# Expert units of a weight ring: one 2 MB transfer with 16 KB runs, or two 1 MB transfers with 8 KB runs

### What is the reference?

```python
D_MODEL, SEQ, DEPTH, N_EXPERTS, D_EXPERT = 1024, 256, 2, 32, 512

def hier_moe(h, wg, bg, we, be, w_gu, w_down):
    t = h.reshape(-1, D)
    ...
    # w: weight of each of the two chosen experts of a token, eid: their numbers
    gates = jnp.sum(jax.nn.one_hot(eid, N_EXPERTS, dtype=jnp.float32) * w[..., None], axis=1)

    def expert(acc, inp):
        wgu, wd, g = inp
        a, u = jnp.split(t @ wgu, 2, axis=-1)
        y = (jax.nn.silu(a) * u) @ wd
        return acc + g[:, None].astype(y.dtype) * y, None

    out, _ = lax.scan(expert, jnp.zeros_like(t), (w_gu, w_down, gates.T))
    return out.reshape(Bsz, S, D)
...
for layer in range(DEPTH):
    h = h + mixer(layer, h)          # HGRN2, then differential attention
    h = h + hier_moe(rmsnorm(h, ffn_norm_g[layer]), ...)
return rmsnorm(h, final_norm_g)
```

### Which lines change?

Each expert unit that goes to the ring is issued as two transfers, the first and the second 8 KB of each partition, both adding to the slot's semaphore; the counts waited for double. Units that were already issued as two halves of 1 MB for their own semaphores keep the first half whole, and their second half becomes two transfers of 512 KB with runs of 4 KB. The units for the spare slots and the projections are issued as before, and TensorE's waits stand where they stood.

```diff
--- before.py
+++ after.py
@@ -311,7 +311,7 @@
         ROT = [0, 0]
         BASE[0] = list(used)
         for u in range(3 * NE):
-            used[(u + ROT[0]) % NS] += u not in IN_SPARE
+            used[(u + ROT[0]) % NS] += 2 * (u not in IN_SPARE)
         B_UNITS = {}
         for name, s in (("k0", 6), ("q0", 7), ("k1", 8), ("q1", 0), ("v0", 1), ("v1", 2), ("o0", 7), ("o1", 8)):
             B_UNITS[name] = place(s)
@@ -358,7 +358,7 @@
             return (3 * (e % 3) + i + ROT[layer]) % NS
 
         def unit_count(layer, e, i, third):
-            return (third + BASE[layer][unit_slot(layer, e, i)] + (0 if 3 * e + i in IN_SPARE else 1)) * 16
+            return (2 * third + BASE[layer][unit_slot(layer, e, i)] + (0 if 3 * e + i in IN_SPARE else 2)) * 16
 
 
         GAIN_SLOT = unit_slot(1, NE - 3, 0)
@@ -406,7 +406,8 @@
 
             def expert_unit(l, e, j, i):
                 s = unit_slot(l, j, i)
-                sp.dma_start(ring[:, s, :].rearrange("p (e n) -> p e n", e=1), unit_source(l, e, i)).then_inc(landed[s], 16)
+                for c in (slice(0, 2048), slice(2048, 4096)):
+                    sp.dma_start(ring[:, s, c].rearrange("p (e n) -> p e n", e=1), unit_source(l, e, i)[:, :, c]).then_inc(landed[s], 16)
 
             def spare_unit(l, e, i):
                 sp.dma_start(spare[i - 1][:, :].rearrange("p (e n) -> p e n", e=1), unit_source(l, e, i)).then_inc(spare_landed[i - 1], 16)
@@ -422,10 +423,11 @@
                         expert_unit(l, e, e % 3, i)
                 freed = (ss.up_half, ss.up_done, ss.down_done)
                 s = unit_slot(l, 0, 0)
-                for part, given_up, arrived in ((0, (first_part, l + 1), refill_landed), (1, (freed[0], 1), landed[s])):
-                    c = slice(2048 * part, 2048 * (part + 1))
-                    sp.wait_ge(*given_up)
-                    sp.dma_start(ring[:, s, c], gu_v[l][:, 3, 0, c]).then_inc(arrived, 16)
+                sp.wait_ge(first_part, l + 1)
+                sp.dma_start(ring[:, s, 0:2048], gu_v[l][:, 3, 0, 0:2048]).then_inc(refill_landed, 16)
+                sp.wait_ge(freed[0], 1)
+                for c in (slice(2048, 3072), slice(3072, 4096)):
+                    sp.dma_start(ring[:, s, c], gu_v[l][:, 3, 0, c]).then_inc(landed[s], 16)
                 for i in range(1, 3):
                     sp.wait_ge(freed[i], 1)
                     expert_unit(l, 3, 0, i)
@@ -447,9 +449,9 @@
                         expert_unit(l, e, e % 3, i)
                 sp.wait_ge(freed[2], NE - 3)
                 s = unit_slot(l, (NE - 1) % 3, 2)
-                for half, arrived in ((0, part_landed), (1, landed[s])):
-                    sp.dma_start(rows(s)[:, 2 * half:2 * half + 2, :],
-                                 expert_w_down[l].rearrange("e (p c) n -> p e c n", p=P)[:, NE - 1, 2 * half:2 * half + 2, :]).then_inc(arrived, 16)
+                for c, arrived in ((slice(0, 2), part_landed), (slice(2, 3), landed[s]), (slice(3, 4), landed[s])):
+                    sp.dma_start(rows(s)[:, c, :],
+                                 expert_w_down[l].rearrange("e (p c) n -> p e c n", p=P)[:, NE - 1, c, :]).then_inc(arrived, 16)
                 if l == 1:
                     sp.wait_ge(ss.up_half, NE - 2)
                     sp.dma_start(GROW, final_norm_g.partition_broadcast(P)).then_inc(final_gain_landed, 16)
```

### What did one profiled run look like?

How to read it: one execution, slowest core, us unless ns; L and a number is a source line. 1 busy time by engine, 2 the same in 40 slices (tenths; PEclk the granted TensorE clock), 3 DMA queues, 4 the chain that set the end, 5 groups by cost and what they waited for, 6 DMA issues and landing times.

```text
span 1151.3 us, 23390 instructions
## 1 busy us (share of the span) xinstructions
PE 885.3 (77%) x10208; PEld 544.8 (47%) x10208; DVE 286.1 (25%) x620; ACT 235.5 (20%) x463; POOL 75.8 (7%) x141
## 2 busy tenths in 40 slices
PE   7999999866666666666779999996767666676665
PEld 7988865433233333333359886553333333333332
DVE  5764531111010110111166854211111110010101
ACT  5865321000000000000055642110000000000001
POOL 1112010000000000000010021000000000000000
PEclk9999999999898998989889999998889898898988
DMA  9864989999999999999994489999999999999996
GB/s 357 271 242 181 370 337 427 427 428 428 429 428 429 428 428 428 429 430 428 425 389 176 151 324 376 414 425 429 429 429 428 428 429 429 429 430 428 428 428 283
DMA packets 51214, 444.15 MB, mean 386 GB/s; under 512 B 8874, under 2 KB 9060, under 8 KB 26084
## 3 DMA queue, kind: packets, MB, share of 16 engines
q1 hardware_dynamic: 51056, 443.51, 93.0%
q10 hardware_dynamic: 116, 0.03, 0.0%
HBM read 442.48 MB, written 1.05 MB: 385 GB/s over the span
## 4 chain that ended last, share of the span: by engine, by line
DMA 62%; PE 33%; DVE 2%; issue 1%; ACT 1%; POOL 0%; SPq 0%; POOLq 0%; DVEq 0%
DMA ring<-in_expert_w_gu_dram 54%; PE PS L658 17%; DMA ring<-in_expert_w_down_dram 7%; PE PS L853 7%; PE PS L875 2%; PE PS L887 1%; PE PS L835 1%; PE PS L637 1%; PE PS L619 0%; PE PS L706 0%; PE PS L842 0%; PE PS L708 0%; DMA H<-in_x_dram 0%; PE PS L1030 0%; PE PS L710 0%
## 5 line engine op out<-in xcount | busy, mean ns | idle before, releaser
L853 PE MATMUL PS<-ring,WK 128*32 128x256 f32 x4032 | 296.0, 446 | 232.5 <-DMA ring<-in_expert_w_gu_dram 232.2
L853 PEld LDWEIGHTS PS<-ring,WK 128*32 128x32 f32 x4032 | 144.2, 125 | 371.9 <-DMA ring<-in_expert_w_gu_dram 195.8
L1735 DVE TENSOR_TENSOR WK<-WK,PS 128x128 f32<-128x128 f32 x64 | 18.4, 288 | 687.0 <-ACT WK L1345 687.0
L875 PE MATMUL PS<-ring,WK 128*32 128x256 f32 x1984 | 119.0, 379 | 2.7 <-DVE WK L1737 1.8
L1345 ACT ACTIVATE WK<-PS 128x128 f32<-128x128 f32 x64 | 17.7, 277 | 502.6 <-PE PS L853 502.5
L887 PE MATMUL PS<-WK 32*128 32x256 f32 x1024 | 93.4, 434 | 6.7 <-ACT WK L1349 1.0
L529 POOL TENSOR_TENSOR WK<-WK 128x256 f32<-128x256 f32 x64 | 39.2, 615 | 763.6 <-DVE WK L1728 745.4
L875 PEld LDWEIGHTS PS<-ring,WK 128*32 128x32 f32 x1984 | 62.7, 110 | 47.2 <-DMA ring<-in_expert_w_down_dram 8.2
L658 PE MATMUL PS<-WK_rounded,ring_rounded 128*128 128x256 f32 x304 | 73.1, 284 | 0.0
L1531 DVE TENSOR_TENSOR ring_rounded<-ring,ring_rounded 128x2048 fp32r<-128x2048 f32 x27 | 61.7, 2293 | 39.7 <-ACT ring_rounded L1212 39.5
L835 PE MATMUL PS<-XN,WK 128*32 128x256 f32 x1024 | 68.5, 385 | 0.9 <-DVE WK L1746 0.8
(11 more groups left out here) (259 smaller groups left out, 790.5 us busy)
## 6 DMA issues: line engine op xcount, KB each, us to landing
ring<-in_expert_w_gu_dram SPq DMA_DIRECT2D x124, 2048.0 KB, 40.7
ring<-in_expert_w_down_dram SPq DMA_DIRECT2D x60, 2048.0 KB, 40.3
ring<-in_a_w_in_dram SPq DMA_DIRECT2D x7, 2048.0 KB, 19.2
ring<-in_w_kv_dram SPq DMA_DIRECT2D x4, 2048.0 KB, 20.3
ring<-in_a_w_out_dram SPq DMA_DIRECT2D x2, 2048.0 KB, 14.7
spare<-in_expert_w_gu_dram SPq DMA_DIRECT2D x2, 2048.0 KB, 13.1
spare<-in_expert_w_down_dram SPq DMA_DIRECT2D x2, 2048.0 KB, 8.9
ring<-in_expert_w_gu_dram SPq DMA_DIRECT2D x4, 1024.0 KB, 7.9
```

The costliest lines, as they stand in the source:

```text
L853: last = mm(PS[CAP * q:CAP * (q + 1), B_GU, 0:2 * FL].rearrange("p (a f) -> p a f", a=2), xe[:, k % 2, k // 2, :], cw[:, :, q, :], start=( ...
L875: last = mm(PS[CAP * q:CAP * (q + 1), B_Y, 0:YL], HG[:, c * CAP:(c + 1) * CAP], w[:, c, q * YL:(q + 1) * YL], start=(c == 0), stop=(c == L ...
L1735: vt(HH, HS, PS[:, B_GU, FL:2 * FL], ALU.mult).then_inc(ss.multiplied, 1)
```

### How long did it take before?

| what | value |
|---|---|
| median of 3 runs | 1154.65 us (1153.04 to 1154.75) |
| the profiled execution's own time | 1153.26 us |
| span of the profiled execution | 1151.3 us |
| TensorE matmul busy | 885.3 us (77% of the span) |
| VectorE / ScalarE / GpSimd busy | 286.1 / 235.5 / 75.8 us |
| HBM read over the span | 442.48 MB, 385 GB/s |
| the weight queue (q1) | 51056 packets, 443.51 MB, 93.0% of 16 engines' span |
| chain that ended last | DMA 62%, PE 33% |

### What was predicted before the run?

The prediction took the weight stream to bound the expert stages. From the kernel before, 12 us for added packets gave 1167 us; raised to about 18 us for a possible per-transfer cost, it gave 1172 us, between 1155 and 1196.

### Faster or slower?

Run time went up by 1.2%.

The changed kernel took 1166.70 us (median of 4 runs, 1165.84 to 1168.90) against 1153.99 us for the kernel before on the same chip: 12.7 us more, a ratio of 1.0115 with a 95% interval of 1.0101 to 1.0129. The profiled execution took 1165.84 us, with a span of 1164.1 us.

The account below looks back on a forecast made before the run.

Parts of the forecast that it names:

- Where the kernel is bound: Expert stages: bound by the weight stream, saturated about 164 to 578 us in layer one, as long in two; about 828 us.
- That no wait gets shorter: Expert units: the change moves no byte and no wait, both halves are waited for together, so nothing can start earlier.
- The price of a packet: DMA engines, expert stream: fixed cost about 9 ns a packet; two 8 KB packets take 1.5% more than one of 16 KB.
- The step from 12 us to 18 us: Expert stages: slowdown taken as 2.2%, about 18 us, since the last unit's 1 MB halves showed 408 GB/s, suggesting a per-transfer cost.
- the packet law: Expert stream: fixed cost per packet plus cost per byte, giving 422 GB/s, 12 us over the two stages, 1167 us.
- That SyncE's second issue hides: SyncE in the expert stages: the second issue for each unit hides behind the queue.
- The way to the other side: Expert stream: no added packet cost below 16 KB, evener spread gains half a per cent, 1150 us; chance 0.06 for faster.

### Why was the prediction right, and where a term of it was off?

The main cause of the 12.7 us is a fixed time for each data packet on its DMA engine, about 9 ns by the rates, in a kernel whose expert stages are bound by the weight stream. The change turns packets of 16 KB into twice as many of 8 KB, and each added one lengthened the kernel by about 8.5 ns for its engine (12.7 us over 24064/16 packets). It is shown by a kernel with the old single transfer for each unit and its old semaphores, in which only the packets were made 8 KB: 1166.61 us, against 1166.70 us with the change and 1154.0 us before. The reverse, two transfers for each unit with 16 KB packets kept (even and odd partitions), took 1155.23 us. Whether the fixed time passes in the engine or in the memory behind it, no run tells apart.

- Where the kernel is bound: right. The last expert unit of the first layer landed 6.1 us later than before and that of the second 12.7 us later, so the whole loss lies in the two stages in which the stream is saturated. The stretch before them kept its rates.
- That no wait gets shorter, since both halves are waited for together: right. No part of the time came back.
- The price of a packet, about 9 ns from the 428 GB/s of 16 KB packets and the 387 GB/s of the projections' 2 KB packets: right. It gave 422 GB/s for 8 KB, and the trace has 422. It holds over a wide range: with 2 KB packets throughout the expert stream 387 GB/s and 1239.47 us, with 1 KB packets 348 GB/s and 1342.65 us. By the kernel's end an added packet costs 8.3 to 8.6 ns, a little less, which fits an estimate: 414 us of full stream at 428 GB/s carry about 84 of a layer's 94 ring units of 2 MB, and the others arrive before the stream is the limit. The Trainium skill (DMA: Bandwidth & Descriptors, Specifications) gives 512 B as the smallest transfer for line rate; for runs on a partition this case does not agree, since 1 KB packets lost 19% of the rate of 16 KB ones.
- The step from 12 us to 18 us: wrong. The forecast of 1172 us went up from the packet law's 1167 us, because a stretch of 5 us with the last unit's 1 MB halves read 408 GB/s, as if each transfer had a price too. The added transfers cost 0.3 to 2.9 us together, not 6: with packets of 8 KB, 1 MB transfers and 2 MB transfers both ran at 422 GB/s over 300 us and ended at 1166.70 and 1166.61 us. The low reading was not noise, since the sixty stretches of 5 us between 240 and 540 us of the kernel before all read 423 to 436 GB/s. It was read for the wrong thing, in two ways. Those halves have runs of 8 KB already (of the 296 packets of that stretch 231 are of 8 KB or more, about 8 KB on average), so the price for each packet is in the 408 too, and was counted twice. And the rate is low at the end of the stage whatever the transfers are: the 5 us at about the same distance from the last unit's landing read 410 GB/s with the single transfers of 8 KB packets and 412 GB/s with the change, where the middle of the stage reads 422 GB/s in both. The law drawn from the long stretches gave 1167 us by itself, and 1166.70 us was measured. What lowers the rate at a stage's end stays open; packets of the 2 KB projections, which follow the first stage, are not all of it, as stretches of 5 us at the end of the second stage of the kernel before read 410 to 416 GB/s too. The Trainium skill (DMA: Bandwidth & Descriptors, Anatomy of one DMA — SWDGE (gpsimd) path) calls trn2's bubble of a semaphore write about one cycle; a bound of 2.9 us for 188 transfers agrees with a small price but is too coarse to show that size.
- That SyncE's second issue hides: right in its outcome, though not as pictured. The issue is not short; it mostly takes 2 us and at times 6 us, in all 292 of the 300 us between 240 and 540 us, and the time from issue to landing fell from 40.7 to 26.6 us, as the queue seems to take a new transfer only when it has room. The chain of waits then names SyncE's issue line for 53% of the span. Read alone, that looks like a new bottleneck. It is not the cause: with one transfer of 8 KB packets for each unit, half as many issues and 32.7 us to landing, the time was the same, and the DMA engines' busy share from 240 to 540 us was 1.01 in both, so they did not run dry.
- The way to the other side, that packets below 16 KB cost nothing more and an evener spread gains half a per cent: refuted by every run with smaller packets.

### What carries over to other kernels?

Where a weight stream sets the end, give each packet the longest run that the layout allows, and price a split by its added packets, not its added transfers: here about 9 ns for each on its engine, 1.5% of the stream's rate from 16 KB to 8 KB, 10% at 2 KB. Two points of that line can be read from the kernel's own trace wherever two run lengths are loaded at a full queue; take the rates from stretches of tens of microseconds in the middle of a stage, and look up the packet sizes of any short stretch before reading a second price from it. Cutting a transfer brought no time back here, where both parts are waited for together; no run waited for the first part by itself. If a transfer must be cut, cut it so that the packets stay long and every piece still spreads over all the partitions.

### What did the runs show that had not been expected?

- A transfer into 64 neighbouring partitions runs at about half the rate. Two transfers for each unit into partitions 0 to 63 and 64 to 127 took 1983.25 us at 226 GB/s; the same bytes and packet sizes into the even and then the odd partitions took 1155.23 us at 428 GB/s. So it is which partitions a transfer reaches, not how many rows it has. The Trainium skill (SBUF — State Buffer, Door 1: The DMA port swizzle) says that bandwidth depends on how many of 16 ports the partitions reach, and by its table the lower 64 reach 8 of them and the even ones all 16; the trace agrees with that. An estimate from that page's clock and width, 8 ports of 32 bytes at 850 MHz, is 218 GB/s; the slices of the second expert stage read 217 to 219 GB/s, those of the first up to 235. Successive transfers to the two sides did not make up for each other, though all were in one queue.
- The queue holds fewer bytes ahead with smaller packets. From issue to landing took 40.7 us with 16 KB packets (where the nine slots set it), 32.7 us with 8 KB packets in one transfer, 26.6 us in two, 19.6 us at 2 KB. By rate times time, an estimate, that is about 1680 packets in flight at 8 KB in one transfer (32.7 us x 422 GB/s / 8 KB), 1370 in two, and 3700 at 2 KB, so neither a fixed count of packets nor of transfers explains it. What sets it stays open.
